# Every second weight transfer from item 67 on is issued by ScalarE instead of SyncE

**Profile.** How to read it: one execution, slowest core, us unless ns; L and a number is a source line. 1 busy time by engine, 2 the same in 40 slices (tenths; PEclk the granted TensorE clock), 3 DMA queues, 4 the chain that set the end, 5 groups by cost and what they waited for, 6 DMA issues and landing times.

```text
span 414.5 us, 4935 instructions; the slowest of 8 cores (411.9 to 414.5 us)
## 1 busy us (share of the span) xinstructions
PE 392.8 (95%) x1922; PEld 267.0 (64%) x1922; DVE 225.3 (54%) x270; ACT 217.9 (53%) x279; POOL 43.6 (11%) x42
## 2 busy tenths in 40 slices
PE   8989999999999899999999999989999899999684
PEld 8868878887877566788878887763543344443222
DVE  2895757773654568899988888794100300000004
ACT  5944437676564877977778677844120421122002
POOL 2531000312111100000000000164050000000000
PEclk9999999999999999999999999999999899999997
DMA  8999999973330999999999999999999999999960
GB/s 201 320 323 329 333 325 272 311 257 103 101 103 0 249 291 273 279 334 283 285 319 335 341 335 338 331 330 337 342 333 332 335 337 332 340 336 315 341 219 25
DMA packets 19801, 116.31 MB, mean 281 GB/s; under 512 B 2610, under 2 KB 3011, under 8 KB 6724
## 3 DMA queue, kind: packets, MB, share of 16 engines
q1 hardware_dynamic: 19040, 114.89, 86.5%
q10 hardware_dynamic: 740, 1.12, 0.9%
HBM read 115.75 MB, written 0.26 MB: 280 GB/s over the span
## 4 chain that ended last, share of the span: by engine, by line
PE 72%; DVE 10%; DMA 10%; ACT 4%; issue 2%; SPq 1%; ACTq 0%; DVEq 0%
PE bank L1196 14%; PE bank L1198 14%; PE bank L1197 14%; PE bank L1508 11%; DMA raw<-w_out 8%; PE bank L1519 5%; PE bank L1529 3%; DVE wl L845 3%; DMA x_in<-x_all 2%; PE bank L1337 2%; ACT wh L563 2%; PE bank L1328 1%; DVE xl L877 1%; DVE wl L833 1%; PE bank L1585 1%
## 5 line engine op out<-in xcount | busy, mean ns | idle before, releaser
L845 DVE TENSOR_TENSOR wl<-raw,wh 128x2048 fp32r<-128x2048 f32 x24 | 54.7, 2288 | 8.8 <-ACT wh L563 8.7
L563 ACT ACTIVATE wh<-raw 128x2048 fp32r<-128x2048 f32 x24 | 45.9, 1915 | 8.4 <-PE bank L1198 5.5
L1508 PE MATMUL bank<-raw,h_own 128*64 128x512 f32 x192 | 46.6, 618 | 1.2 <-DVE h_own L871 1.2
L845 DVE TENSOR_TENSOR wl<-raw,high 128x2048 fp32r<-128x2048 f32 x16 | 36.5, 2288 | 4.1 <-ACT high L563 4.1
L563 ACT ACTIVATE high<-raw 128x2048 fp32r<-128x2048 f32 x16 | 30.6, 1919 | 4.3 <-PE bank L1198 4.3
L1135 DVE TENSOR_TENSOR xT<-xT,bank 128x256 f32<-128x256 f32 x4 | 1.7, 422 | 54.4 <-PE bank L1585 54.4
L1196 PE MATMUL bank<-wl,hT 128*128 128x512 f32 x68 | 27.7, 407 | 1.2 <-DVE wl L845 0.9
L1149 DVE TENSOR_TENSOR aT<-bank,sg 128x128 f32<-128x128 f32 x11 | 3.2, 292 | 46.7 <-ACT sg L807 46.7
L1508 PEld LDWEIGHTS bank<-raw,h_own 128*64 128x64 f32 x192 | 12.6, 140 | 22.3 <-issue 20.1
L1196 PE MATMUL bank<-xl,wh 128*128 128x512 f32 x64 | 26.4, 413 | 0.0
L1198 PE MATMUL bank<-wh,hT 128*128 128x512 f32 x64 | 25.3, 396 | 0.0
(11 more groups left out here) (260 smaller groups left out, 824.9 us busy)
## 6 DMA issues: line engine op xcount, KB each, us to landing
raw<-w_in SPq DMA_DIRECT2D x30, 1024.0 KB, 19.0
raw<-w_out SPq DMA_DIRECT2D x15, 1024.0 KB, 8.9
raw<-w_su SPq DMA_DIRECT2D x7, 1024.0 KB, 12.9
raw_high<-w_in SPq DMA_DIRECT2D x6, 1024.0 KB, 10.7
raw<-w_q SPq DMA_DIRECT2D x4, 1024.0 KB, 23.5
raw<-w_k SPq DMA_DIRECT2D x4, 1024.0 KB, 27.8
raw<-w_ao SPq DMA_DIRECT2D x4, 1024.0 KB, 14.8
raw<-w_sv SPq DMA_DIRECT2D x4, 1024.0 KB, 10.3
```

The lines of the kernel that those rows point to most:

```text
L563: nc.scalar.activation(hi_of(n), raw_of(n), ACT.Copy).then_inc(w_hi, 1)
L845: nc.vector.tensor_tensor(lo_of(n), raw_of(n), hi_of(n).bitcast(F32), ALU.subtract).then_inc(w_lo, 1)
L1508: ins = nc.tensor.matmul(bank[b][side(kk % 2), :], h_own[:, kk, :], piece(raw_of(n), k), start=kk < 2, stop=kk >= KD - 2)
```

**Starting point.**

- time, median of 3 runs: 417.1 us (416.7 to 417.55)
- profiled execution, its own time: 416.48 us
- its span, slowest core: 414.5 us (cores 411.9 to 414.5)
- PE busy: 392.8 us (95%)
- DVE, ACT busy: 225.3 us (54%), 217.9 us (53%)
- queue q1 (SyncE): 19040 packets, 114.89 MB, 86.5% of 16 engines
- queue q10 (ScalarE): 740 packets, 1.12 MB, 0.9%

**Reference program.**

```python
for i in range(2):                       # one attention layer, one gMLP layer
    h = rms_norm(x, mixer_norm_w[i])
    x = x + (forgetting_attention(...) if i == 0 else spatial_gating_mixer(...))
    x = x + swiglu_ffn(rms_norm(x, ffn_norm_w[i]), ffn_w_in[i], ffn_w_out[i])
return rms_norm(x, final_norm_w)

def spatial_gating_mixer(h, w_in, ln_g, ln_b, w_s, b_s, w_out):
    u, v = split(gelu(h @ w_in))
    ...                                  # v: LayerNorm, causal mixing within 128 tokens
    return (u * mixed) @ w_out

def swiglu_ffn(h, w_in, w_out):
    g, u = split(h @ w_in)
    return (silu(g) * u) @ w_out
```

**Modification.** From item 67 on, the odd items are issued by ScalarE on its own DMA queue, 17 of them: 67 to 77 and 81 to 93 and 97 to 103, odd numbers only. Items 79 and 95, which are in the room "hidden0", the even ones and the last two stay with SyncE. ScalarE issues them in `fetch`, which it calls behind its copies of the products: every item whose place is free by then is issued. `fetch` is called after the Gelu of each sv block, in `copy_block` for su and in1, and once between su and in1, behind item 71's predecessor, so that items 81, 83 and 85 are issued there together. Places, semaphores and the sizes of transfers are the same.

```diff
+SECOND_QUEUE = [m for m in range(FIRST["su"] + 10, N_ITEMS - 2) if m % 2 and SLOT[m] != "hidden0"]
...
         @block.sync
         def _(sp):
...
-            for n in LOADS[2:]:
+            for n in [m for m in LOADS[2:] if m not in SECOND_QUEUE]:
...
         @block.scalar
...
+            to_fetch = list(SECOND_QUEUE)
+
+            def fetch(used):
+
+                while to_fetch and BEFORE[to_fetch[0]] < used:
+                    m = to_fetch.pop(0)
+                    act.wait_ge(items_used, BEFORE[m] + 1)
+                    act.dma_start(raw_of(m), source(m)).then_inc(w_loaded[SLOT[m]], 16)
...
                 nc.scalar.activation(v[:, b * BLK:(b + 1) * BLK], bank[4 + b % 2][:, :], ACT.Gelu, scale=r_col[:, 1:2])\
                     .then_inc(vg_done, 1)
+                fetch(n + 2)
                 if b < 3:
                     hi(n + 5)
...
                 nc.scalar.activation(y[:, b, :], bank[4 + b][:, :], ACT.Copy).then_inc(y_copied, 1)
+                fetch(n)
...
+            fetch(FIRST["in1"] - 2)
             residual_out(1, FIRST["in1"])
+            fetch(FIRST["in1"])
             own_squares(1)
```

More of the change, by code:

```diff
@@ L406, in loads_before, with source @@
             return len([m for m in range(n + 1) if m not in PIECED and SLOT[m] == SLOT[n]])
+        def source(n):
+            name, first = [(m, FIRST[m]) for m, _ in ITEMS if FIRST[m] <= n][-1]
+            return weights[name][n - first]
         @block.sync
         def _(sp):
-            def source(n):
-                name, first = [(m, FIRST[m]) for m, _ in ITEMS if FIRST[m] <= n][-1]
-                return weights[name][n - first]
             def item(n):
```

**Effect.** Run time went up by 1.1%.

The changed kernel took 1.0114 times the kernel before, 95% interval 1.0066 to 1.0162: about 4.8 us more than the 417.0 us that the kernel before took in the same runs. (The median over all its runs was 423.6 us, from 419.5 to 460.3; the ratio leaves out executions in which one die ran disturbed, at a lower clock.) On a second chip, where both ran again, the ratio was 1.0087, interval 1.0057 to 1.0117. The profiled execution has cores from 415.5 to 421.5 us, where the kernel before had 411.9 to 414.5.

The account below looks back on a forecast made before the run. Transfers bound the kernel from item 67 on; the last landing plus a fixed tail stays unchanged, and a quarter of a possible 3.9 us loss adds 1 us: 418.1 us, range 415.6 to 422.5 us, slower at 0.46.

Parts of the forecast that it names:

- The last landing doesn't move: From item 67 on: the change neither removes bytes nor adds room, so the last landing shifts by zero, only its order.
- ScalarE pays nothing for the issues: From item 67 on: 17 issues of about 0.33 us move to ScalarE, busy 3.5 us in 20, costing nothing.
- If the SyncE queue lags, TensorE keeps up: 0 us: At the end: items 102, 104 and 105 land last and TensorE keeps up, 0 us lost.
- if ScalarE's lags, 3.9 us are: At the end: item 103 lands last, items 103, 104 and 105 are computed behind it, 3.9 us more.
- the weaker one: ScalarE's queue: 512 KB of mixing weights needed 10.1 us, where half of 335 GB/s would take 3.1 us.
- The sum: Whole kernel: the end is the last landing plus a fixed tail of about 16 us; zero change for the landing.
- items 81, 83 and 85 for issued together and late: They wait longer for ScalarE's next copy; the other queue's backlog fills the engines meanwhile, so nothing is lost.
- a better-fed set of DMA engines: From item 67's load on: two queues give 1% over 335 GB/s, last landing 1.5 us earlier, 415.6 us; faster 0.22.
- a tail of 16 us: At the end: a fixed time of about 16 us behind the last landing, last item's work starting at 398.56 us.

Follow-up runs that it names:

- the kernel with the strict alternation: The changed kernel with items 79 and 95 issued by ScalarE too: 430.3 us at the median, the kernel before 429.8 us in the same runs.

**Why the prediction was right about the side, and wrong about the way.**

**The forecast of a slowdown held.** I had forecast 418.1 us, between 415.6 and 422.5, with slower the likeliest. The ratio of 1.0114 on 417.0 us is 421.7 us: inside the range, near its upper end, and 4.8 us over the kernel before, where I had named 1 us. It got there by a path that I had put at nothing, so that the time lies in the range is in part luck. The cause: the broken alternation between the two queues lands item 95, the first of the last layer, 11.2 us later (384.7 us instead of 373.5 on core 4), so TensorE has no time left over when it starts on it, and the clock that falls while it waits is added on top.

**The last landing doesn't move: right to about 1 us.** Item 105 landed at 404.0 us before and 404.1 us after on core 4; over the eight cores it landed 0.1 to 2.5 us later, with medians of 403.0 and 404.2 us, one execution of each. That is as much as the 1 us that I had forecast for the whole, and too little for the loss: the last fold of out1 started 1.0 us behind this landing before, and 2.4 to 7.8 us behind it after. The DMA engines' share was 0.98 to 1.01 from 290 to 390 us in both. The Trainium skill says in DMA: Bandwidth & Descriptors, section Issuing engines are not separate DMA queues, that transfers issued from several engines run on the same 16 DMA engines and interleave. The trace agrees: both queues together held the engines' share where one had it.

**ScalarE pays nothing for the issues: right here.** Each took 0.33 to 0.36 us, and no wait of TensorE from 300 us on names ScalarE. But it hung on a queue with at most four transfers outstanding at an issue: with every item from 67 on issued by ScalarE, the issues of the last two items, in four pieces each, held it for 11.0 and 14.0 us, TensorE waited 16.7 us for its copies, and the kernel took 1.035 times the kernel before.

**"If the SyncE queue lags, TensorE keeps up: 0 us": this step failed, and it is the cause of the loss.** I had split the outcome in two: if SyncE's queue lags, its items 102, 104 and 105 land last and nothing is lost; if ScalarE's lags, 3.9 us are. I let SyncE's queue lag only over the last three items, and took ScalarE's for the weaker one, from one transfer of 512 KB that needed 10.1 us. Neither held. That transfer had only small ones beside it on its queue and came in packets of 4 KB, where the items' have 8 KB; its queue moved 187 packets in the 10.1 us and the other 395. So it was no measure of a queue with a backlog. From 336 to 345 us ScalarE's queue got 210 packets and SyncE's 213, so each landed an item in about 6.3 us. And each odd item that stays on SyncE, 79 and 95, puts all even items behind it a turn back. Item 94 landed at 378.1 us instead of 370.0 and item 95 at 384.7 us instead of 373.5, while items 97 and 99, not needed yet, had landed by 378.9 us. TensorE waited in in1 and for item 95 (9.6 us in all on core 4), at a time when ScalarE's queue carried transfers that it did not need yet. With items 79 and 95 moved to ScalarE as well, item 95 landed at 375.2 us, no wait for a transfer was left in in1, and the last fold started 1.0 us behind the last landing again on five cores and 1.4 us on a sixth (the other two ran at a granted clock of 0.81 there). That kernel took 430.3 us on another chip, where the kernel before took 429.8 us; the cores with a clock of 0.98 or more took 409.9 and 410.4 us, while the changed kernel cost the median core 2.4 us on a second chip (413.1 us and 410.7). It has no interval of its own, but with the landings it leaves the order as the cause. Issuing the same 17 items four items later, which would make things worse if ScalarE's late issue were the cause, brought item 95 in at 370.4 us and a ratio of 1.0048 (0.996 to 1.0137).

**Why a wait 20 us before the end costs at the end.** Before, TensorE started item 95 at 375.0 us on core 4 and had 29 us until the last landing for work of 20.3 us (measured from item 95 to the last fold on a core with the clock at 1.00 and no wait, when the waits ahead of it were filled with short matmuls of no use); what was over were its waits of 7.5 us in out1. Now it started at 384.8 us, with 19.3 us left. The slack is used up: 384.8 + 20.3 = 405.1 us, just where the last fold started before. The late start alone costs nothing on this core, and by the same sum 0 to 1.5 us on the eight, an estimate. Whatever slows TensorE after that is added to the time.

**The sum had no term for the clock.** What slowed it was the granted clock. TensorE was idle for 1.4, 2.8 and 3.6 us of the three stretches of 10 us from 360 us on (core 0), and around item 95 the granted clock fell to 0.50, the 1.2 GHz level, on all eight cores, for 3.4 to 10.2 us; the item took 3.0 to 3.7 us there and not 1.9. From item 95 to the last fold it took 21.7 us on core 4, whose clock was low for 3.4 us, and 26.2 us on core 0, where the same work with the clock at 1.00 took 20.3. That is 1.4 and 5.9 us more, and the clock that was not granted in these stretches adds up to 1.5 and 6.3 us, an estimate from its record. So on most cores the larger part of the delay behind the last landing is the clock's. The metric is the slowest core, so it takes the worst of eight. The Trainium skill, TensorE: Matmul & The Clock Gate, section What's actually happening, has the clock gated by default and released by activity; the traces agree in that the clock stayed at 1.00 from 360 us to the fold on six of eight cores when short matmuls of no use filled those waits. With them, on the second chip, the last fold started 1.9 us behind the last landing at the median, and 3.2 us without them, and the kernel took 416.7 us beside 417.9 us for the changed one and 414.0 us for the one before. The ratios, 1.0071 (1.0049 to 1.0093) and 1.0087 (1.0057 to 1.0117), overlap, so that the clock's share of the kernel's time isn't settled, and the order of landing remains what starts it.

**One part of the 7 us in the profile may not be the change's.** The slowest core took 421.5 us in the profiled execution and 414.5 us before. Cores 0 and 1, the slowest, were granted 0.81 for 27 us at the end. Such stretches also appear where nothing waits: with items 79 and 95 moved to ScalarE too, two cores had 0.81 from 333 to 413 us with TensorE busy up to the last fold. No run shows whether the waits had a part in it here. On the second chip, whose profile has no such stretch, the changed kernel was still 0.87% slower.

**Three slips.** I took items 81, 83 and 85 for issued together and late. ScalarE issued each when its place came free, at 309.1, 312.7 and 316.1 us against 308.5, 313.1 and 316.6 us before. And I took a better-fed set of DMA engines for the strongest way to a gain: there was none to be had, with the engines' share at 0.98 to 1.01 from 290 to 390 us before and after. And I read the matmuls that start at 398.56 us as the last item's, with a tail of 16 us. They are item 103's; the last item starts at 402.61 us and lands at 404.4 us on that core, and the tail behind that landing is 10.1 us. From the last fold of out1 on it took 9.0 to 9.5 us on every core, before and after, so this slip didn't touch the sum.

**What to carry to other kernels.**

When the DMA engines are full, a second queue brings no bytes but decides their order: two queues with work get half each (210 and 213 packets here), so split the items strictly in turn, in the order of use, and look for the exceptions in the list (here two of 39 items), since one item too many on a queue delays all behind it by a turn. Judge each transfer by its landing against its first use, not by the last landing alone; a wait in the middle uses up the slack of the end and can lower TensorE's clock as well. An engine that also computes should issue transfers only on a queue with few outstanding: here four cost nothing, and ten held it for 11 us.

**What the runs showed of the hardware that was not expected.**

- An issue on ScalarE holds it for microseconds when some ten transfers are outstanding on its queue: 11.0 and 14.0 us for four pieces of 256 KB each, where an issue with at most four outstanding takes 0.33 to 0.36 us.
- Besides 1.00 and 0.50 the record of the granted clock has stretches of 0.81, on some cores and not on others of one execution: 27 us on cores 0 and 1 of the changed kernel, 80 us on cores 0 and 1 of the kernel with the strict alternation, and about 163 us from 11 us on at four or all eight cores of the chip on which four of the experiments ran, where the kernel before took 429.8 us and not 414 to 417. No run here tells what brings them on.
- Three matmuls of 128x512 on 64 columns that all write one half of the partitions took 2.6 us, where the four of an item, which write the halves in turn, take 1.9 us: 0.87 and 0.48 us each. No run changes the halves alone.
